# One PSUM bank for the outputs of two attention mixers, three for projections, and merges and scalings at another place in VectorE's order

**Profile.** How to read it: one execution, slowest core, us unless ns; L and a number is a source line. 1 busy time by engine, 2 the same in 40 slices (tenths; PEclk the granted TensorE clock), 3 DMA queues, 4 the chain that set the end, 5 groups by cost and what they waited for, 6 DMA issues and landing times.

```text
span 2464.9 us, 48569 instructions; the slowest of 8 cores (2439.2 to 2465.0 us)
## 1 busy us (share of the span) xinstructions
PE 1939.8 (79%) x13692; PEld 1059.0 (43%) x13882; DVE 1375.7 (56%) x3629; ACT 1311.5 (53%) x2434; POOL 1079.4 (44%) x1700
## 2 busy tenths in 40 slices
PE   2678886676779699998786878676766977999897
PEld 1244544444455344443333544453534633444343
DVE  3256766687856722223564576677787574222265
ACT  3266776677757512223444678676777763222243
POOL 4143735633344345544661645354414433455343
PEclk9889997898989699999999999888999977999999
DMA  9848978789999946633966786877999896566144
GB/s 234 135 87 125 146 128 154 119 155 154 157 129 133 180 65 78 65 50 112 192 161 97 109 146 123 140 148 131 155 163 142 130 178 101 56 73 82 60 142 149
DMA packets 942573, 313.20 MB, mean 127 GB/s; under 512 B 896572, under 2 KB 925288, under 8 KB 941928
## 3 DMA queue, kind: packets, MB, share of 16 engines
q1 hardware_dynamic: 795872, 258.29, 55.4%
q0 software_dynamic: 144288, 49.16, 19.3%
q10 hardware_dynamic: 2152, 2.64, 0.5%
HBM read 139.97 MB, written 26.23 MB: 67 GB/s over the span
## 4 chain that ended last, share of the span: by engine, by line
PE 46%; issue 12%; DVE 12%; DMA 8%; SPq 8%; POOL 6%; ACT 4%; POOLq 2%; DVEq 1%; ACTq 0%
PE ps L648 14%; DMA arena<-arena 8%; PE ps L655 7%; SPq L1786 5%; PE ps L732 5%; DVE arena L1208 4%; PE ps L694 4%; PE ps L667 3%; PE ps L745 3%; DVE arena L1205 3%; PE ps L738 2%; PE ps L837 2%; PE ps L877 2%; POOLq L610 1%; PE ps L851 1%
## 5 line engine op out<-in xcount | busy, mean ns | idle before, releaser
L1205 DVE TENSOR_SCALAR_CACHE_REDUCE arena<-ps,arena 128x1024 f32<-128x1024 f32 (+7 forms) x384 | 374.2, 990 | 170.4 <-PE ps L853 79.2
L648 PE MATMUL ps<-arena 128*128 128x512 bf16 x1504 | 362.9, 381 | 17.0 <-SPq L610 15.4
L1013 ACT ACTIVATE arena<-arena 128x1152 bf16<-128x1152 f32 (+15 forms) x256 | 301.9, 1198 | 130.6 <-DMA arena<-arena 75.7
L1007 ACT ACTIVATE arena<-arena 128x1152 bf16<-128x1152 f32 (+15 forms) x256 | 305.5, 1198 | 95.2 <-DVE arena L1201 75.3
L1389 DVE SCALAR_TENSOR_TENSOR arena<-arena,ps 128x512 f32<-128x512 f32 x192 | 132.0, 688 | 385.5 <-ACT arena L1077 383.3
L1077 ACT ACTIVATE arena<-ps 128x512 f32<-128x512 f32 x192 | 114.6, 597 | 412.3 <-PE ps L655 412.3
L851 PE MATMUL ps<-arena 128*128 128x512 bf16 (+3 forms) x580 | 179.5, 372 | 108.7 <-DVE arena L1205 78.7
L1208 DVE TENSOR_SCALAR_CACHE_REDUCE arena<-ps 128x1024 f32<-128x1024 f32 (+1 forms) x224 | 205.2, 953 | 105.1 <-PE ps L837 105.0
L732 PE MATMUL ps<-arena 128*128 128x512 bf16 x791 | 209.0, 411 | 35.4 <-DMA arena<-arena 13.3
L648 PEld LDWEIGHTS ps<-arena 128*128 128x128 bf16 x1536 | 150.8, 98 | 197.6 <-issue 18.3
L1541 POOL TENSOR_TENSOR arena<-arena 128x512 f32<-128x512 f32 x96 | 122.2, 1273 | 227.9 <-ACT arena L946 227.6
(11 more groups left out here) (187 smaller groups left out, 3497.0 us busy)
## 6 DMA issues: line engine op xcount, KB each, us to landing
arena<-w_in POOLq DMA_DIRECT2D x68, 256.0 KB, 5.8
arena<-x SPq DMA_DIRECT2D x32, 512.0 KB, 10.4
arena<-arena SPq DMA_TRANSPOSE x700, 3.8
x_scr<-arena SPq DMA_DIRECT2D x16, 512.0 KB, 3.2
arena<-x_scr SPq DMA_DIRECT2D x16, 512.0 KB, 4.6
out<-arena SPq DMA_DIRECT2D x16, 512.0 KB, 3.1
u_scr<-arena SPq DMA_DIRECT2D x14, 512.0 KB, 3.1
arena<-u_scr SPq DMA_DIRECT2D x14, 512.0 KB, 7.0
```

The source lines that it names most:

```text
L648: pe.matmul(PS(pg), WG[wb][:, kc, br, :], hT[:, kc, tb * 512:(tb + 1) * 512], start=kc == 0, stop=kc == 7)
L1007: act.activation(out=PBV(n, m)[:, 0:N], in_=SB[s_slots(n)[m]][:, 0:N], func=AF.Exp, scale=-1.0, bias=last_min(n, m), accum_out=dcol).then_ ...
L1013: act.activation(out=PB[slot4(n)][:, 0:N], in_=SB[s_slots(n)[0]][:, 0:N], func=AF.Exp, scale=-1.0, bias=last_min(n, 0)).then_inc(s_P.h, s_ ...
L1205: ins = dve.tensor_scalar(out=out, in0=ps, scalar1=rsl[:, i:i + 1], scalar2=start, op0=ALU.mult, op1=ALU.min, accum_out=min_col(n, m, came ...
```

**Timings so far.**

- median of 3 runs: 2462.45 us (2457.85 to 2464.13)
- profiled execution, its own time: 2467.57 us
- span of its slowest core: 2465.0 us (cores 2439.2 to 2465.0)
- granted TensorE clock by core: 0.910 to 0.923
- TensorE busy: 1939.8 us, 79%
- VectorE busy: 1375.7 us, 56%
- ScalarE busy: 1311.5 us, 53%
- GpSimd busy: 1079.4 us, 44%

**Computes.**

```python
D_MODEL = 1024; BATCH = 8; SEQ = 2048; DEPTH = 2
for l in range(DEPTH):
    h = rms_norm(x, norm_pre[l])
    u = h @ w_in[l]
    (a_q, a_k, a_v, a_z, b_q, b_kv, b_kr, b_z,
     c_q, c_k, c_v, c_z, g) = jnp.split(u, split_points, axis=-1)
    # first mixer, a: 4 heads, 2 maps of 64, values of 128
    #   s = q k^T / 8 + bias; w = softmax(s0) - lam * softmax(s1); oa = w @ v
    oa = (rms_norm(diff_attention(...), da_subln[l]) * (1.0 - lam_init)).reshape(B, S, DA_WIDTH)
    # second mixer, b: 8 heads, q and k of 64 + 32 (rotary), values of 64, from latents
    ob = mla_attention(q_nope, q_rope, k_nope, k_rope, v_m).reshape(B, S, MLA_WIDTH)
    # third mixer, c: 8 heads, window 128, with sinks
    oc = sliding_window_attention(...)
    gates = jax.nn.sigmoid(g).reshape(B, S, N_BRANCHES, D_MODEL)
    y = (gates[:, :, 0] * ((oa * jax.nn.silu(a_z)) @ w_br_a[l])
         + gates[:, :, 1] * ((ob * jax.nn.silu(b_z)) @ w_br_b[l])
         + gates[:, :, 2] * ((oc * jax.nn.silu(c_z)) @ w_br_c[l]))
    x = x + rms_norm(y @ w_out[l], norm_post[l])
    x = x + jax.nn.sigmoid(x @ w_ple_gate[l]) * (p[l] @ w_ple_proj[l])
```

**Change tried.** For the first two mixers all outputs go to bank 4, and the projection units rotate over banks 5, 6 and 7, up to the last unit before the third mixer; from there it is as before. `unit_ahead`, whose copy a unit waits for, becomes the last earlier unit in the same bank. `merge` and `b_scale` no longer stand behind all minima of their slot but directly behind its first one, and `merge` stands one slot earlier.

```diff
--- before.py
+++ after.py
@@ -547,7 +547,7 @@
 
     def o_bank(n):
 
-        return 4 + (n % 2 if JOBS[n][0] == "c" else (n // (2 if JOBS[n][0] == "a" else 4)) % 2)
+        return 4 + n % 2 if JOBS[n][0] == "c" else 4
 
     def gate_of(st, hd):
 
@@ -577,14 +577,17 @@
     ALLU = FIRST + [u for n_ in range(NJ + 1) for u in units_before(n_)]
     UPOS = {u: i for i, u in enumerate(ALLU)}
 
+    LASTB = UPOS[("cq", 0, 3)]
+
     def unit_bank(u):
 
-        return UPOS[u] % 4 if UPOS[u] < 8 else 6 + UPOS[u] % 2
+        pos = UPOS[u]
+        return pos % 4 if pos < 8 else 5 + pos % 3 if pos <= LASTB else 6 + pos % 2
 
     def unit_ahead(u):
 
-        pos = UPOS[u]
-        return ALLU[pos - 4] if 4 <= pos < 8 else ALLU[pos - 2] if pos >= 10 else None
+        ahead = [v for v in ALLU[0 if UPOS[u] < 8 else 8:UPOS[u]] if unit_bank(v) == unit_bank(u)]
+        return ahead[-1] if ahead else None
 
     TMPU = [u for u in ALLU if u[0] in ("az", "bz", "cz", "lat", "kv", "bq")]
     TPOS = {u: i for i, u in enumerate(TMPU)}
@@ -1210,6 +1213,15 @@
                 ins.then_inc(s_T.h, s_T.mark(*key))
                 came[m] += 1
                 before[m] = key
+                if r == 0:
+                    outputs(n)
+
+        def outputs(n):
+            for j in DUE.get(n - 1, []):
+                if JOBS[j][0] == "a" and j % 2 == 1:
+                    merge(j)
+                if JOBS[j][0] == "b" and j % 4 == 3:
+                    b_scale(j)
 
         def merge(n):
 
@@ -1257,7 +1269,7 @@
             q4 = s // 4
             side = side_of(st, hd)
             z, z0 = gate_of(st, hd)
-            bank = 4 + (n // 4) % 2
+            bank = 4
             dve.wait_ge(s_V.h, s_V.at(l, n))
             if q4 == 0 and hd % 4 == 0:
                 dve.wait_ge(s_post.h, s_post.at(l, (st + "z", hd // 4, 7)))
@@ -1297,14 +1309,11 @@
                 dve.wait_ge(s_nw.h, s_nw.n)
                 dve.tensor_scalar(out=stat[:, 40:41], in0=stat[:, 40:41], scalar1=-lam_init(l), scalar2=None, op0=ALU.add).then_inc(s_nw.h, s_nw.mark())
                 dve.wait_ge(s_nw.h, s_nw.n)
-            for j in DUE.get(n - 2, []):
-                if JOBS[j][0] == "a" and j % 2 == 1:
-                    merge(j)
+            if n >= NA + NB:
+                outputs(n)
             for j in DUE.get(n - 1, []):
                 if JOBS[j][0] == "c":
                     c_scale(j)
-                if JOBS[j][0] == "b" and j % 4 == 3:
-                    b_scale(j)
 
             if n <= NJ and ("lat", 15) in units_before(n):
                 dve.wait_ge(s_st.h, s_st.at(l, 15))
```

**Outcome.** The kernel now needs 4.2% more time.

| | before | after |
|---|---|---|
| median | 2462.45 us | 2566.22 us (5 runs, 2561.24 to 2764.61) |
| ratio, 95% interval | | 1.042 (1.0397 to 1.0442) |
| span of the profiled execution | 2465.0 us | 2560.3 us (cores 2533.0 to 2560.3) |
| granted TensorE clock by core | 0.910 to 0.923 | 0.889 to 0.902 |
| VectorE busy | 1375.7 us | 1382.3 us |

The change makes the kernel 4.2% slower. All ratios, and the times given for the experiments, leave out executions in which one die ran at a lower clock than the other; here these are the ones of 2748.98 and 2764.61 us, and the other three took 2561.24 to 2566.22 us.

A forecast was written before the change was run, and what follows sets the result against it. No engine was taken as full in the mixers; hand-overs between engines set the end of a layer's attention. 2462.45 us, minus 11 for projection waits, plus 3 for the single output bank, gave about 2454 us, range 2435 to 2477.

The forecast's parts named there:

- Half of the projections' waits vanish and half of that reaches the end, 11 us: Projections waiting for ScalarE to empty their bank, about 43 us in two layers: a third bank was to save about 11 us.
- ... the merge stands ahead of these, so nothing is lost: First mixer, one output bank: the reusing product's long tile has later scores waiting for minima anyway, merge ahead; cost nothing.
- The price of the single output bank in the second mixer, 0.05 us for each of 64 groups: Second mixer: reusing product waits for first minimum and scaling, next scores behind it; mostly hidden where DMA limits; 3 us.
- The strongest way to the other side: VectorE lacks scores for half the scaling's time in 64 groups: 34 us lost, 11 back, 2485 us; slower had chance 0.22.

**Why the prediction was wrong.**

2454 us were forecast, within 2435 to 2477, and 2566.22 us measured: the kernel became 4.2% slower. The main cause is that the change lengthens two waits in which TensorE's next scores, and with them VectorE's next work, are held up. In the first mixer a merge was put ahead of the second map's minimum, for which the next scores wait. In the second mixer, with one output bank, a product waits for the scaling, and the next scores stand behind it. Taken in steps (stage times over both layers, means of the eight cores), the new order on VectorE alone made the first mixer 64.2 us longer and the second 5.1; one output bank in place of two then added 1.1 and 36.5 us; and the third projection bank took off 12.3 and 4.9. In all that is 53.0 us more in the first mixer and 36.7 in the second.

- **Half of the projections' waits vanish and half of that reaches the end, 11 us: the sign was right, the size too small.** Projections waited 21.3 us a layer for ScalarE to empty their bank, 3.1 us after the change, so that far more than half vanished. With the third bank left unused, all else as in the change, the two mixers took 17.2 us longer; the total times alone do not show the gain, as their intervals overlap (ratios of 1.0512 and 1.042 to the kernel before).
- **"... the merge stands ahead of these, so nothing is lost": this step failed.** It was said that in the first mixer the product that reuses the bank belongs to a long tile whose later scores wait for minima anyway. For the product's wait this holds: one output bank in place of two, with the merge there, cost 1.1 us. But the step put the merge's own place at nothing. The scores of the keys beyond the first 1024 need the banks of both maps, so they wait for both minima, and the merge, 1.45 us, now stood between the two. From the first minimum to those scores it went from 2.51 to 3.96 us in a sample tile, and the scores' wait for these minima from 37.8 to 69.5 us in the first layer. With the old banks and only the new order the first mixer took 383.0 and 380.5 us in the two layers, against 351.4 and 347.9 before; with the merge one minimum later and the old banks, 348.2 and 346.7. With the banks of the change the later merge gave 361.2 and 356.1 us, and there the product waited 26.1 us for it: the single output bank does cost time once the merge is later.
- **The price of the single output bank in the second mixer, 0.05 us for each of 64 groups: mis-sized.** It measured 36.5 / 64 = 0.57 us. The order of the instructions was foreseen: the next tile's scores stand behind a product that waits for the first minimum and the scaling of 1.06 us. What was wrong is that a limit by the DMA would hide it. The DMA share, 0.91 over that stage before, fell to 0.80 at the same bytes while the stage grew; the transposes did not make up for the delay. Whether they limited the stage before was not tested. In the sample tile the product waited 2.24 us, and VectorE stood idle for 1.64 us. Two runs show that this is the cause: with two output banks again and the new order the second mixer took 310.0 and 310.1 us, and with one output bank but the waiting product put behind the next scores 309.0 and 306.5, against 309.1 and 305.9 before and 327.8 and 323.9 with the change.
- **The strongest way to the other side** was this loss at 34 us, near the 36.5 measured, and by the same cause, VectorE without scores. But it stood alone: the first mixer's 53.0 us were not in it, and so its 2485 us were 81 us short.

The Trainium skill ("Perfetto Trace Analysis", section Optimization Strategy) advises to look at the gaps on the engine in question and at which semaphore ends them. This case agrees with that, and adds that one must follow the wait to the instructions behind it in program order: the 54.7 us that products waited for the scaling in the first layer cost time because scores stood behind them. With the product behind the next scores 18.0 us of that wait remained, and the second mixer took no longer than before the change.

**What to carry to other kernels.**

Before an instruction is moved forward on an engine in order, name what the instructions that it overtakes release, and how soon the other engine needs that; here 32 merges a layer of 1.45 us, between two minima, cost the stage 34 to 35 us of some 348, and one place later nothing, both with two output banks. A wait for a buffer costs what stands behind it in program order, so a single buffer can do if the work that the others need is issued ahead of the waiting instruction, as in the second mixer here. A high share of busy DMA in a stage is no ground to count a delay on another engine as hidden: at a share of 0.91 the second mixer still grew by 18 to 19 us a layer.

**What the runs showed of the hardware.**

With the waits TensorE's granted clock fell. In the first layer the first mixer had a mean of 0.91 before and 0.88 after, the second mixer 0.92 and 0.86. With the order of the change but two output banks the second mixer had 0.91, and with one output bank and the waiting product behind the next scores 0.93. The scores' waits for minima in the first mixer were 2.5 us each on average and 4.7 at most (69.5 us in 28 waits), and 1.7 and 3.6 us before (37.8 us in 22). TensorE's busy time for the same matmuls rose from 276.19 to 282.64 us in the first mixer and from 226.40 to 241.25 in the second. The mean of the first mixer's product matmuls (128x128) in the first layer rose from 234 to 248 ns.

The Trainium skill ("TensorE: Matmul & The Clock Gate", Part 1) says that the clock of the array, 1.2 or 2.4 GHz, is low by default and that activity lifts it. The rows agree in direction: more idle time, lower mean clock, each mean lying between the two levels. How much of the lost time is owed to the clock and how much to the waits themselves was not separated.
